# In-place decay products used one pair later, fp32r decay rows, and a group norm by logarithm and exponential

## The diff under test

There are three parts. The decays of a pair go to one of two alternating buffers and the products are formed in place over them; TensorE's output product of pair t-1 and VectorE's use of it stand in step t, and the last pair's in the `z` units (`LATE`). The decay rows are kept in fp32r as a high part (rows 0 to 15) and a remainder (rows 32 to 47) of a 64-row operand, and one fp32r matmul of 512 columns against a 0/1 column with two ones replaces two fp32 matmuls of 256. The group norm takes exp(-0.5 ln(x)) on ScalarE instead of a square root there and a reciprocal on VectorE, starts behind the second unit of the down projection, and its scaling is spread over the four units after that, two tiles each.

```diff
+        pick = sb("pick", [64, HEADS], F32R)
...
-        dec = work[:, 0:6, :].rearrange("p (r a) (b c) -> p r (a b) c", r=2, b=2)
-        prod = work[:, 6:12, :].rearrange("p (r a) (b c) -> p r (a b) c", r=2, b=2)
+        rowF = mhi[0:64, 0:2, :]
+        decays = [work[:, 6 * a:6 * a + 6, :].rearrange("p (r a) (b c) -> p r (a b) c", r=2, b=2) for a in range(2)]
+        wide_a = work[:, 14, :]
...
-                    do["ssd_out"](l, t)
+                    if t:
+                        do["ssd_out"](l, t - 1)
+                    do["ssd_prod"](l, t)
                 for t in range(KB):
+                    if t == LATE:
+                        do["ssd_out"](l, KB - 1)
                     one("z", l, t)
                 for k, b in enumerate(MIX1_ORDER):
                     one("mixdown", 16 * l + k, b, k == 0, k == 15)
-                    if k == 0:
+                    if k == 1:
                         do["group_norm"](At(u, n, 0), l)
                         n += 2
+                    if 2 <= k <= 5:
+                        do["group_scale"](l, 2 * k - 4)
```

TensorE:

```diff
-                mm(f[:, 0:HALF], a[:, 0, 0:16], triu, start=True, stop=True)
+                mm(f[:, 0:HALF], a(0, 0, 64), triu, start=True, stop=True)
...
-                    for d in range(2):
-                        last = mm(bank[r][:, d, :], spreader(16, 2 * j + r), rowF[:, d, :], start=True, stop=True)
-                    last.then_inc(s["bc_ready"], 1)
+                    mm(bank[r][:, :, :].rearrange("p a t -> p (a t)"), spreader(2 * j + r),
+                       rowF.rearrange("p a t -> p (a t)"), start=True, stop=True).then_inc(s["bc_ready"], 1)
...
-                    pe.wait_ge(s["y1_ready"], it)
+                    pe.wait_ge(s["y1_ready"], it - (j > 0))
...
-                pe.wait_ge(s["xtok_ready"], it + 1)
+                pe.wait_ge(s["xtok_ready"], it + 1 + (j < KB - 1))
+                prod = decays[j % 2]
```

ScalarE:

```diff
+                dec = decays[j % 2]
+                if it >= 2:
+                    act.wait_ge(s["y_ready"], it - 1)
...
-                    if it:
-                        act.wait_ge(s["prod_ready"], 2 * it + r - 1)
...
             def group_norm(at, l):
                 for q in range(2):
+                    act.wait_ge(s["gssq_ready"], 4 * l + 2 * q + 2)
+                    A(work[:, 2 * q:2 * q + 2, :], bank[4 + (at.cn + q) % 4][:, :, :], ACT.Ln, scale=4.0 / D,
+                      bias=epsilon(EPS1)).then_inc(s["psum_free"], 1)
+                for q in range(2):
                     act.wait_ge(s["psum_free"], at.n + q + 1)
-                    A(work[:, 2 * q:2 * q + 2, :], work[:, 2 * q:2 * q + 2, :],
-                      ACT.Sqrt).then_inc(s["groot_ready"], 1)
-                for k in range(KB):
+                    A(work[:, 2 * q:2 * q + 2, :], work[:, 2 * q:2 * q + 2, :], ACT.Exp,
+                      scale=-0.5).then_inc(s["groot_ready"], 1)
+
+            def group_scale(l, first):
+                for k in range(first, first + 2):
                     act.wait_ge(s["gy_ready"], 8 * l + k + 1)
                     copy(mhi[:, k, :], y1[:, k, :]).then_inc(s["mhi_ready"], 1)
```

VectorE:

```diff
+                for d in range(2):
+                    copy(rowF[:, d, :], bank[2 + d][0:64, 0, :]).then_inc(s["cumv_ready"], 1)
+                dve.wait_ge(s["cumv_ready"], 5 * l + 3)
+                for d in range(2):
+                    TT(rowF[32:48, d, :], bank[2 + d][32:48, 0, :], rowF[32:48, d, :].bitcast(F32),
+                       SUB).then_inc(s["cumv_ready"], 1)
...
-                        ins = STT(prod[:, r, a:b, :], dec[:, r, a:b, :], dts[:, c, 16 * d + hd:16 * d + hd + 1],
+                        ins = STT(dec[:, r, a:b, :], dec[:, r, a:b, :], dts[:, c, 16 * d + hd:16 * d + hd + 1],
                                   s6[:, a:b, :], MUL, MUL)
...
-            def group_norm(at, l):
-                for q in range(2):
-                    dve.wait_ge(s["gssq_ready"], 4 * l + 2 * q + 2)
-                    TS(work[:, 2 * q:2 * q + 2, :], bank[4 + (at.cn + q) % 4][:, :, :], 4.0 / D, EPS1,
-                       MUL, ADD).then_inc(s["psum_free"], 1)
-                for q in range(2):
-                    dve.wait_ge(s["groot_ready"], 2 * l + q + 1)
-                    ins = nc.vector.reciprocal(work[:, 2 * q:2 * q + 2, :], work[:, 2 * q:2 * q + 2, :])
-                ch.link(ins)
-                for k in range(KB):
+            def group_scale(l, first):
+                dve.wait_ge(s["groot_ready"], 2 * l + first // 4 + 1)
+                for k in range(first, first + 2):
                     STT(y1[:, k, :], y1[:, k, :], col(f"gn{l}", k), work[:, k // 2, :],
                         MUL, MUL).then_inc(s["gy_ready"], 1)
-                    if k:
-                        mix_rest(16 * l + 7 + k, k - 1, y1[:, k - 1, :])
-                mix_rest(16 * l + 15, KB - 1, y1[:, KB - 1, :])
+                for k in range(first, first + 2):
+                    mix_rest(16 * l + 8 + k, k, y1[:, k, :])
```

More of the change, by code:

```diff
@@ L46 @@
 ADA = DEPTH * 48
+LATE = 3
 WINDOWS = 3
@@ L115, in build @@
         row1, rstd = rows[:, 0, :], rows[:, 1, :]
-        rowF = rows[0:HEADS, :, :]
         token = sb("token", [P, 1])
+        pick = sb("pick", [64, HEADS], F32R)
         bank = [ctx.enter_context(nc.psum_tensor(f"bank{b}", [P, 2, T], F32)) for b in range(8)]
@@ L126, in col, with spreader @@
             return par[:, a:a + width]
-        def spreader(rows, k):
-            a = COLS["ident"][0] + k
-            return par[0:rows, a:a + 1].to_broadcast([rows, P])
+        def spreader(k):
+            return pick[:, k:k + 1].to_broadcast([64, P])
         def halves(a, n):
@@ L576, in cum, with a @@
                 pe.wait_ge(s["a_ready"], l + 1)
-                a = sml[:, 0, :].rearrange("p (c h) -> p c h", c=2)
+                def a(c, d, width=HEADS):
+                    at = 64 * (2 * c + d)
+                    return wide_a[:, at:at + width]
                 triu, ones, tril = col("triu", 0, P), cols("ones"), cols("tril")
                 o = bank[1][:, 0, 0:64].rearrange("p (c h) -> p c h", c=2)
-                mm(o[:, 0, 0:16], triu, a[:, 0, 0:16], start=True, stop=True)
-                mm(o[:, 0, 16:32], ones, a[:, 1, 16:32], start=True, stop=False)
@@ L582, in cum @@
[L582 to L587, removed]
-                mm(f[:, 0:HALF], a[:, 0, 0:16], triu, start=True, stop=True)
-                mm(f[:, HALF:T], a[:, 0, 0:16], ones, start=True, stop=False)
@@ L590, in cum @@
[L590 to L593, removed]
+                mm(o[:, 0, 0:16], triu, a(0, 0), start=True, stop=True)
+                mm(o[:, 0, 16:32], ones, a(1, 1), start=True, stop=False)
+                mm(o[:, 0, 16:32], tril, a(0, 1), start=False, stop=True)
@@ new lines, in cum @@
+                mm(o[:, 1, 0:16], ones, a(0, 0), start=True, stop=False)
+                mm(o[:, 1, 0:16], triu, a(1, 0), start=False, stop=True)
+                mm(o[:, 1, 16:32], tril, a(1, 1), start=True, stop=True)
+                f, b = bank[2][0:64, 0, :], bank[3][0:64, 0, :]
+                mm(f[:, 0:HALF], a(0, 0, 64), triu, start=True, stop=True)
+                mm(f[:, HALF:T], a(0, 0, 64), ones, start=True, stop=False)
+                mm(f[:, HALF:T], a(1, 0, 64), triu, start=False, stop=True)
@@ L595, in ssd_scores @@
+                mm(b[:, 0:HALF], a(1, 1, 64), ones, start=True, stop=False)
+                mm(b[:, 0:HALF], a(0, 1, 64), tril, start=False, stop=True)
+                mm(b[:, HALF:T], a(1, 1, 64), tril, start=True, stop=True).then_inc(s["cum_ready"], 1)
             def ssd_scores(l, j):
@@ L598, in ssd_scores @@
                     pe.wait_ge(s["xbc_ready"], 16 * (l + 1))
-                    pe.wait_ge(s["cumv_ready"], 3 * (l + 1))
+                    pe.wait_ge(s["cumv_ready"], 5 * (l + 1))
                 if j % 2 == 0:
@@ L797, in _ @@
                 "norm": norm, "xbc": up, "dt": dt, "cum": cum, "xbc_last": nothing, "sc_c": up, "sc_v": up, "sc_b": up,
-                "z": up, "ssd_scores": ssd_scores, "ssd_out": ssd_out, "mixdown": mixdown,
-                "group_norm": group_norm, "residual": nothing, "f_gate": up, "f_up": up, "f_hid": nothing,
+                "z": up, "ssd_scores": ssd_scores, "ssd_prod": nothing, "ssd_out": ssd_out, "mixdown": mixdown,
+                "group_norm": group_norm, "group_scale": nothing, "residual": nothing, "f_gate": up, "f_up": up, "f_hid": nothing,
                 "d_gate": up, "d_up": up, "d_hid": nothing,
@@ L870, in ssd_scores @@
                 if j == 0:
-                    act.wait_ge(s["cumv_ready"], 3 * (l + 1))
+                    act.wait_ge(s["cumv_ready"], 5 * (l + 1))
+                dec = decays[j % 2]
+                if it >= 2:
+                    act.wait_ge(s["y_ready"], it - 1)
                 for r in range(2):
@@ L904, in z @@
                 act.wait_ge(s["unit_done"], at.u + 1)
```

(57 more changed lines are left out.)

## The computation

```python
a_cs = jnp.cumsum(a, axis=2)
seg = a_cs[:, :, :, None] - a_cs[:, :, None, :]
decay_ls = jnp.exp(jnp.where(mask, seg, -jnp.inf))
scores = jnp.einsum('bclgn,bcsgn->bclsg', cm, bm)
y_diag = jnp.einsum('bclsgr,bcsgrp->bclgrp', scores[..., None] * decay_ls, xdt)
...
y = y_f + y_b + xs * d_skip.astype(f32).reshape(SSD_GROUPS, HEADS_PER_GROUP)[..., None]
y = y.reshape(bsz, length, D_SSD) * jax.nn.silu(z.astype(f32))
yg = y.reshape(bsz, length, SSD_GROUPS, D_SSD // SSD_GROUPS)
yg = yg * lax.rsqrt(jnp.mean(yg * yg, axis=-1, keepdims=True) + RMS_EPS)
return (yg.reshape(bsz, length, D_SSD) * norm_w.astype(f32)).astype(z.dtype)
```

## Where the time went without the edit

| | |
|---|---|
| median of 3 runs | 2467.99 us (2467.94 to 2468.45) |
| the profiled execution's own time | 2467.73 us |
| its span in the profile | 2466.0 us |
| TensorE busy | 2319.4 us, 94% |
| VectorE busy | 1951.8 us, 79% |
| ScalarE busy | 1517.8 us, 62% |
| chain that ended last: PE / DVE / ACT | 81% / 11% / 6% |
| mean granted TensorE clock | 0.975 |

### Its profile

How to read it: one execution, slowest core, us unless ns; L and a number is a source line. 1 busy time by engine, 2 the same in 40 slices (tenths; PEclk the granted TensorE clock), 3 DMA queues, 4 the chain that set the end, 5 groups by cost and what they waited for, 6 DMA issues and landing times.

```text
span 2466.0 us, 42306 instructions
## 1 busy us (share of the span) xinstructions
PE 2319.4 (94%) x14536; PEld 2090.2 (85%) x14536; DVE 1951.8 (79%) x2703; ACT 1517.8 (62%) x2065; POOL 51.5 (2%) x101
## 2 busy tenths in 40 slices
PE   7998999999989997899989789999999999999997
PEld 7888999898889996899988778888888888888886
DVE  5676699766668986867757678888989898989896
ACT  5655455565545555354452467777778777777775
POOL 0000011000001100001000000000000000000000
PEclk9999999999999998999999789999999999999999
DMA  6333577433346862258731179898989898989894
GB/s 228 124 115 132 196 298 293 154 137 115 126 171 240 303 241 86 86 197 306 278 139 69 69 309 382 320 374 315 378 320 376 316 382 316 383 314 381 314 380 173
DMA packets 90075, 606.40 MB, mean 246 GB/s; under 512 B 10000, under 2 KB 10128, under 8 KB 22544
## 3 DMA queue, kind: packets, MB, share of 16 engines
q1 hardware_dynamic: 76032, 554.51, 59.2%
q0 software_dynamic: 13968, 50.86, 6.1%
HBM read 604.29 MB, written 1.05 MB: 245 GB/s over the span
## 4 chain that ended last, share of the span: by engine, by line
PE 81%; DVE 11%; ACT 6%; issue 2%; DMA 0%; DVEq 0%; ACTq 0%; SPq 0%
PE bank L730 12%; PE bank L732 12%; PE bank L731 12%; PE bank L519 12%; PE bank L520 12%; PE bank L521 12%; DVE wlo L1073 2%; DVE work L1187 2%; PE bank L559 2%; ACT work L879 2%; PE bank L739 1%; ACT whi L819 1%; PE bank L791 1%; PE bank L776 1%; PE bank L687 1%
## 5 line engine op out<-in xcount | busy, mean ns | idle before, releaser
L1073 DVE TENSOR_TENSOR wlo<-raw,whi 128x1024 fp32r<-128x1024 f32 x712 | 848.6, 1221 | 200.8 <-ACT whi L819 200.3
L819 ACT CAST whi<-raw 128x1024 fp32r<-128x1024 f32 x712 | 733.0, 1050 | 100.6 <-PE bank L732 53.4
L519 PE MATMUL bank<-nhi,whi 128*128 128x256 f32 x2048 | 599.0, 292 | 28.3 <-DVE nlo L1078 15.5
L520 PE MATMUL bank<-nhi,wlo 128*128 128x256 f32 x2048 | 586.1, 286 | 0.0
L521 PE MATMUL bank<-nlo,whi 128*128 128x256 f32 x2048 | 585.8, 286 | 0.0
L730 PE MATMUL bank<-whi,mhi 128*128 128x512 f32 x1344 | 529.8, 394 | 2.2 <-issue 2.2
L732 PE MATMUL bank<-whi,mlo 128*128 128x512 f32 x1344 | 524.4, 390 | 0.0
L731 PE MATMUL bank<-wlo,mhi 128*128 128x512 f32 x1344 | 523.5, 390 | 0.0
L519 PEld LDWEIGHTS bank<-nhi,whi 128*128 128x128 f32 x2048 | 398.7, 195 | 41.7 <-issue 37.2
L1073 DVE TENSOR_TENSOR wlo<-area,whi 128x1024 fp32r<-128x1024 f32 x336 | 391.0, 1219 | 27.1 <-ACT whi L819 27.1
L520 PEld LDWEIGHTS bank<-nhi,wlo 128*128 128x128 f32 x2048 | 400.4, 196 | 0.4
(11 more groups left out here) (254 smaller groups left out, 1932.5 us busy)
## 6 DMA issues: line engine op xcount, KB each, us to landing
raw<-weights SPq DMA_DIRECT2D x356, 1024.0 KB, 5.6
area<-weights SPq DMA_DIRECT2D x168, 1024.0 KB, 7.0
area<-ada POOLq DMA_DIRECT2D x96, 512.0 KB, 4.5
par<-params SPq DMA_DIRECT2D x1, 2754.0 KB, 16.5
h<-x_t SPq DMA_DIRECT2D x1, 1024.0 KB, 6.9
out_t<-area SPq DMA_DIRECT2D x1, 1024.0 KB, 3.9
cond<-cond_rows POOLq DMA_DIRECT2D x1, 512.0 KB, 4.0
par<-params SPq DMA_DIRECT2D x1, 105.0 KB, 6.7
```

Source lines behind the costliest of these rows:

```text
L519: mm(out, whi[:, slot, w], xh, start=start, stop=False, skip_group_check=True)
L520: mm(out, wlo[:, slot, w], xh, start=False, stop=False, skip_group_check=True)
L819: copy(whi[:, at.slot, :], src).then_inc(s["hi_ready"], 1)
L1073: TT(wlo[:, at.slot, :], at.source()[0], whi[:, at.slot, :].bitcast(F32), SUB).then_inc(s["lo_ready"], 1)
```

## Measured

New time over old: 0.9825, so faster.

The changed kernel takes 2424.65 us (median; 2423.21 to 2425.04) against 2467.97 us before. The ratio is 0.9825, with a 95% interval of 0.9811 to 0.9838: 43.3 us less, inside the predicted range and 9.7 us above the predicted time. (One further run, at a mean granted clock of 0.741, took 2867.31 us and is left out.) The profiled execution took 2424.27 us, with a span of 2422.6 us and a mean granted clock of 0.97.

What follows compares the result with a forecast made beforehand. TensorE and a serial chain through the other engines were taken to bound the loop together. Saving 36 us in the loop and 17 us in the group norm, 2468 less 53 gave 2415 us, range 2401 to 2438.

Steps and rivals of the forecast that it cites:

- that TensorE's work bounds the loop: State-space loop: 13.5 us of TensorE work plus about 1 us of waiting make a head pair's 14.4 to 14.5 us.
- waiting for the products: State-space loop: about 1 us per pair, gone once output products read buffers filled one pair earlier.
- the broadcasts: Decay broadcasts on TensorE in the loop: two fp32r matmuls of 512 columns take 0.46 us instead of 2.14 per pair.
- The output products: TensorE in the loop: two output products of 1.08 us each per pair, counted in its 13.5 us of work.
- Three units of weights: TensorE in the loop: three units of 24 matmuls at 0.116 us each take 8.35 us per pair.
- The loop's gain: State-space loop: a pair takes 11.9 us, 2.5 us less for each of 16 pairs, 40 us, of which 36 us remain.
- filling and draining the new order: State-space loop: starting and ending the new order keeps some 4 us of the 40 us saved.
- The group norm: Group norm: about 9 us lost per layer to a TensorE gap and low clock; nearly all saved, 17 us for two layers.
- The other side: Loop: VectorE waits 2.2 us per pair for the previous product; pair 16.4 us, kernel 2482 us; slower by over 0.2%: 0.03.

## Looking back

### Why the prediction was right in the total and wrong about what bounds the loop

**The main cause of the 43.3 us.** Two things, each undone alone. With the order of the loop put back alone the kernel took 2451.5 us, 26.9 us more than the changed kernel's 2424.65 us. With the group norm put back alone it took 2439.9 us, 15.2 us more. With the decay rows put back to fp32 alone it took 2423.9 us: that third part of the change bought nothing.

**The step that failed: that TensorE's work bounds the loop.** The prediction took a pair's step of 14.45 us as 13.5 us of TensorE's work and 1 us of waiting for the products, and took 1.7 us of the work (the broadcasts) and the wait away: 11.9 us. In fact the step was a round trip between ScalarE and VectorE, whose in-order queues hand each other weight casts and remainders, the short convolution's product, its centre tap and its result. The pair's products stood in this ring before; the change moved them behind the short convolution, out of it, and the wait of ScalarE for the short product fell from 3.50 to 1.62 us, which is the 1.9 us that the step lost (14.45 to 12.55 us). Three runs show it. Giving TensorE back 1.3 us of work per pair left the step at 12.5 us. Putting the old order back, with that work still saved, gave 14.49 us, as before. Taking one exchange out of the ring, by moving the centre tap to VectorE, brought the step to 11.32 us and the kernel to 2405.0 us, with TensorE's work unchanged. That the total came out near is thus in part luck: the work that the prediction took off TensorE bought nothing, and the new order bought 1.9 us a pair where it was credited with 1 us.

**The sizes of TensorE's work.** The broadcasts were priced at 2.14 us a pair before and 0.46 after; the traces have 1.99 and 0.72, so 1.3 us less instead of 1.7. The output products were kept at 2.16 us, but take 1.09 us now, because both heads run at once. Three units of weights were put at 8.35 us, from 69 matmuls counted in an 8 us window; that count takes in matmuls cut by the window's edges, and in the timeline they start 0.12 us apart, 8.6 us for the three units. TensorE's work thus fell by 2.3 us a pair, more than the 1.7 us of the forecast. The 1.3 us of the broadcasts only became waiting, as the 2.92 us for VectorE at the transposes of the third step. The 1.07 us of the output products were needed: with the rows back in fp32 TensorE was busy throughout a step of 12.53 us, so another 1.07 us would have brought the step to some 13.6 us. That is an estimate from these times; no run shows it.

**The loop's gain.** Forecast at 36 us, the traces show 28.9 us: 1.9 us a pair instead of 2.5, the term that was mis-sized because its cause was another one, and 1.5 us instead of 4 us for filling and draining the new order. These 7 us and the 2.5 us given back, below, make up nearly all of the 9.7 us between the forecast of 2415 and the measured 2424.65 us.

**The group norm.** Forecast at 17 us, it gave 17.0 us between cuts of the two traces and 15.2 us by putting it back alone. The mechanism was as forecast: 6.6 us of reciprocals and the scaling behind them kept VectorE from splitting weights, TensorE ran dry for 5.5 us, and the 8 us window in which it began again had a clock of 0.63. In the changed kernel ScalarE does two loads of its function tables (1.28 us each, where the kernel before had one) and four passes of 0.6 to 0.7 us in place of two square roots and VectorE's reciprocals, while TensorE works through units split earlier. How the gain divides between the reciprocals, the later start and the scaling spread over four units was not tested.

**The other side.** The forecast's way to a slower kernel, VectorE waiting 2.2 us in each pair for the previous pair's product on top of its other waits, did not occur. VectorE's addition follows its multiplication without a gap (they start at 131.25 and 131.59 us), because TensorE had finished that product at 126.84 us: the wait fell on TensorE instead.

**Given back.** 2.5 us of the 45.9 us that loops and group norms saved are lost elsewhere. Most of them, 1.7 us, are lost in the first part of the second block, whose code is the same: 130.38 us before, 132.05 us after. Another 0.7 us went in the first block's feed-forward parts, 201.5 us each before and 201.8 and 201.9 us after. One window of each, the kernel before and then the changed one, about 10 us into that part (its length, the busy times of PE, PEld, DVE, ACT and POOL, the granted clock, the DMA share, GB/s):

```profile
948.30:958.30 10.00, 5.86 (x25) 4.72 (x23) 6.40 (x13) 3.38 (x7) 0.00 (x0) 0.84 0.01 2
```

```profile
903.20:913.20 10.00, 5.97 (x21) 4.90 (x19) 5.38 (x10) 2.64 (x6) 0.00 (x0) 0.67 0.00 0
```

Much the same sparse work got a granted clock of 0.84 before and 0.67 after. With the rows back in fp32 the stretch took 130.48 us, its window at 0.84 again, and this made up 1.6 of the 2.6 us that the loops of that kernel lost. In the runs with the old loop order, the old group norm and the centre tap on VectorE it took 131.6, 131.9 and 131.3 us. The traces show the clock and the time together; why the clock falls differently when the same work merely starts at another time was not tried, so this cause is argued and not shown.

### What to carry to other kernels

When several engines show waits and none is full, follow one of them through a whole period of the loop and write down who ended each wait: if the waits lead back to the start without the engine with the most work, the period is a ring between in-order queues. Then taking work from the engine with the most of it buys nothing once that work fits into the period (2423.9 against 2424.65 us), moving a piece out of the ring can buy up to its length, less where another path closes the ring (here 1.9 us for products of 3.6 us), and removing a hand-over can pay even when it gives the busier of the two engines more to do (19.7 us). Long single instructions on an engine that also feeds TensorE are to be counted twice, once for the gap (5.5 us here) and once for the lower clock after it (0.63 over the next 8 us).

### What the hardware showed that was not expected

Output products of two heads, of 64 columns each, ran at the same time when both were ready. In the kernel before, each head's products waited for VectorE on their own; in the changed one all are ready. TensorE's timeline, before and then after:

```profile
132.53 1.05 PE L628 MATMUL bank<-work,ring 128*64 128x256 f32 x4 [0.52 <-DVE work L1190]
```

```profile
125.75 1.09 PE L643 MATMUL bank<-work,ring 128*64 128x256 f32 x8
```

Half of a pair's products took 1.05 us, and all of them take 1.09 us; the two heads write to partitions 0 to 63 and 64 to 127. The Trainium skill, "TensorE: Matmul & The Clock Gate", "Part 3: Packing small matmuls — row/col tiling", says that matmuls on different column groups of the array run concurrently and that the start partition of the output picks the group; it gives 2.38 times for three tiles of 32 columns. The trace agrees, for fp32 and 64 columns, with nearly 2 times for two tiles.

The Trainium skill, "Perfetto Trace Analysis", "Identifying the Most-Contended Engine", says that the matmuls' busy share is no good measure of how close TensorE is to its roofline, and proposes the share of peak arithmetic and the weight loads' share. The first half fits this case, where TensorE shows 94% before and after. The weight loads' share does not tell what bounds the loop here: it went from 85% to 86% while the kernel's time fell by 1.75%.

One more thing could be seen: work saved on TensorE can come back as a lower clock. Three steps in a row, from 120.79 to 158.45 us of the changed kernel, had granted clocks of 1.00, 0.95 and 0.91; TensorE waited 0.78 us for VectorE at the transposes before the second and 1.72 us at those before the third. The same steps with the rows in fp32, where TensorE was busy throughout, had 1.00 in all three, though two windows just before them, from 95.90 to 121.10 us, had 0.95 and 0.92. It cost nothing in these steps, since the ring set their length.
